# A gated recurrence: pairs of nearby tokens multiplied in blocks of 32 by 32, and the next unit's beginning spread over the levels

### What is the reference?

```python
bcum = jnp.cumsum(gi, axis=2)                       # gi = log f, f the gate; k = 1 - f
o_inter = jnp.einsum('bhtk,bhkv->bhtv', qi * jnp.exp(bcum), state)
rel = bcum[:, :, :, None, :] - bcum[:, :, None, :, :]
decay = jnp.exp(jnp.where(incl, rel, -jnp.inf))
scores = jnp.einsum('bhtk,bhsk,bhtsk->bhts', qi, ki, decay)
o_intra = jnp.einsum('bhts,bhsv->bhtv', scores, vi)
...
state = state * jnp.exp(blast[:, :, 0, :, None]) + jnp.einsum(
    'bhsk,bhsv->bhkv', ki * jnp.exp(blast - bcum), vi)
```

### What does the change do?

The levels below 32 tokens, and the diagonal, are multiplied only within blocks of 32 by 32, four per tile, each in its own group of 32 columns of TensorE and all into one bank; they are masked into a narrow tile `near` and put into the scores at the end, by four copies of ScalarE. The two upper levels are multiplied as the half blocks that count (two of 32 by 32, one of 64 by 64) and copied into the scores with no mask. Scores have two buffers instead of three and are zeroed once per layer. Of the next unit's beginning one piece is placed per level, from level 0 on; the end of the last unit starts at level 2; the filler runs in every level, with its modulation ahead of its projections, and at 1.1 instead of 1.2 pieces per level in layer 1.

```diff
+SMALL, BLOCK = 5, 32
...
+def pieces_of(u, lv):
+
+    if lv < SMALL:
+        return [(at, at) for at in range(0, P, BLOCK)], BLOCK
+    n = 1 << lv
+    return [(at + n * u.d, at + n * (1 - u.d)) for at in range(0, P, 2 * n)], n
...
 def tensor_level_pairs(k, pe, st):
...
-    for use, i0, i1 in st.banks:
-        wait_drained(k, pe, use)
-        for i in range(i0, i1):
-            done = k.nc.tensor.matmul(k.bank[use.bank][:, (i - i0) * P:(i - i0 + 1) * P], st.x[:, i * P:(i + 1) * P],
-                                      st.x[:, i * P:(i + 1) * P], start=True, stop=True)
-        done.then_inc(k.full[use.bank].sem, k.full[use.bank].mark(pe, use.full))
+    wait_drained(k, pe, use)
+    pieces, n = pieces_of(u, lv)
+    for i in range(m.tiles):
+        for key, query in pieces:
+            done = k.nc.tensor.matmul(k.bank[use.bank][key:key + n, i * n:(i + 1) * n], st.x[:, i * P + key:i * P + key + n],
+                                      st.x[:, i * P + query:i * P + query + n], start=True, stop=True,
+                                      tile_position=(0, key))
+    done.then_inc(k.full[use.bank].sem, k.full[use.bank].mark(pe, use.full))
...
 def tensor_same_pairs(k, pe, st):
...
+    for i in range(m.tiles):
+        for at in range(0, P, BLOCK):
+            tokens = slice(i * P + at, i * P + at + BLOCK)
+            done = k.nc.tensor.matmul(k.bank[use.bank][at:at + BLOCK, i * BLOCK:(i + 1) * BLOCK], u.keys[:, tokens],
+                                      u.buffers["q"][:, tokens], start=True, stop=True, tile_position=(0, at))
...
 def vector_level_masked(k, dve, st):
...
+    k.nc.vector.copy_predicated(halves(u.near[:, 0:n, :]), mask,
+                                halves(k.bank[use.bank][:, 0:n * BLOCK].rearrange("p (n t) -> p n t", n=n))).then_inc(
+        k.drained[use.bank].sem, k.drained[use.bank].mark(dve, use.empty))
...
+def vector_level_far(k, dve, st):
...
+    for left, (key, query) in reversed(list(enumerate(reversed(pieces)))):
+        k.nc.vector.tensor_copy(
+            u.scores[key:key + n, 0:m.tiles * P].rearrange("p (n t) -> p n t", t=P)[:, :, query:query + n],
+            k.bank[use.bank][key:key + n, 0:m.tiles * n].rearrange("p (n t) -> p n t", t=n)).then_inc(
+            k.drained[use.bank].sem, k.drained[use.bank].mark(dve, use.empty - left))
...
+def scalar_near_spread(k, act, st):
...
+    for at in range(0, P, BLOCK):
+        act.activation(u.scores[at:at + BLOCK, 0:m.tiles * P].rearrange("p (n t) -> p n t", t=P)[:, :, at:at + BLOCK],
+                       u.near[at:at + BLOCK, 0:m.tiles, :], ACT.Copy).then_inc(on.sem, on.mark(act, u.id))
...
         def between(n):
-            if n + 1 < len(units):
-                yield from self.begin(*units[n + 1])
-            if n:
-                yield from self.end(*units[n - 1])
+
+            begin = self.begin(*units[n + 1]) if n + 1 < len(units) else iter(())
+            end = None
+            for lv in range(LEVELS):
+                piece = list(next(begin, []))
+                if lv >= 2 and n:
+                    end = end or self.end(*units[n - 1])
+                    for _ in range(1 if lv < 4 else 2):
+                        piece += next(end, [])
+                yield piece
 
         def filler_of(hc):
+            yield from beside[hc]()
             if hc + 1 < HGH:
                 yield from self.project(hc + 1)
-            yield from beside[hc]()
...
-            if lv == 2 * (n % 2) and n < len(units):
+            if lv == 0 and n < len(units):
                 others = between(n)
-            for _ in range(2):
-                yield next(others, [])
-            if n % 2 or lv >= 2:
-                owed += 1.5 if self.sides == 2 else 1.2
-                while owed >= 1:
-                    owed -= 1
-                    yield next_piece(filler)
+            yield next(others, [])
+            owed += 1.5 if self.sides == 2 else 1.1
+            while owed >= 1:
+                owed -= 1
+                yield next_piece(filler)
```

More of the change, by code:

```diff
@@ L67, in gla_masks @@
 def gla_masks():
-    s, t = np.arange(P)[:, None], np.arange(P)[None, :]
-    out = np.zeros((2, LEVELS + 1, P, P), np.float32)
-    for lv in range(LEVELS):
+    key, query = np.arange(P)[:, None] % BLOCK, np.arange(BLOCK)[None, :]
+    out = np.zeros((P, 2, SMALL + 1, BLOCK), np.float32)
+    for lv in range(SMALL):
         m = 1 << lv
[L74 to L77, removed]
+        same = key // (2 * m) == query // (2 * m)
+        out[:, 0, lv] = same & (key // m % 2 == 0) & (query // m % 2 == 1)
+        out[:, 1, lv] = same & (key // m % 2 == 1) & (query // m % 2 == 0)
+    out[:, :, SMALL] = (key == query)[:, None]
     return out
@@ L91, in constants @@
     c["c_causal_neg"] = np.where(before, 0.0, -1e30).astype(np.float32)
-    c["c_gla"] = np.ascontiguousarray(gla_masks().transpose(2, 0, 1, 3))
+    c["c_gla"] = gla_masks()
     f32 = np.float32
@@ L324 @@
     "gla_sums", "gla_log_key", "gla_key_sums", "gla_gap_key", "gla_gap_query", "gla_decay", "gla_query", "gla_tile",
-    "gla_rest", "gla_rest_exp", "gla_in_exp", "gla_in_query", "gla_states", "gla_normed", "gla_out",
+    "gla_rest", "gla_rest_exp", "gla_spread", "gla_in_exp", "gla_in_query", "gla_states", "gla_normed", "gla_out",
     "swish_soft", "swish",
@@ L2668 @@
 Keys = namedtuple("Keys", "m u")
+Floor = namedtuple("Floor", "m u")
 LogSums = namedtuple("LogSums", "m u")
-SamePairs = namedtuple("SamePairs", "m u banks")
-SameMasked = namedtuple("SameMasked", "m u banks after")
-LogKeys = namedtuple("LogKeys", "m u banks")
+SamePairs = namedtuple("SamePairs", "m u use")
+SameMasked = namedtuple("SameMasked", "m u use free")
+LogKeys = namedtuple("LogKeys", "m u use")
 LevelDecays = namedtuple("LevelDecays", "m u lv x after")
 LevelQueries = namedtuple("LevelQueries", "m u lv x")
-LevelPairs = namedtuple("LevelPairs", "m u lv x banks")
-LevelMasked = namedtuple("LevelMasked", "m u lv banks before")
+LevelPairs = namedtuple("LevelPairs", "m u lv x use")
+LevelMasked = namedtuple("LevelMasked", "m u lv use before")
+LevelFar = namedtuple("LevelFar", "m u lv use")
+NearSpread = namedtuple("NearSpread", "m u masked")
 EndGaps = namedtuple("EndGaps", "m u kd after")
@@ L2726, in set_up @@
         k, l, at = self.k, self.l, AT_WORK + 54
-        self.gla = k.nc.alloc_sbuf_tensor_at(f"b{l}_gla", [P, 2, LEVELS + 1, P], U8, offset=ARENA + (at + 21) * 1024)
-        self.wide = place(k, f"b{l}_gla_wide", AT_WORK + 39, [2, LEVELS + 1, P])
+        self.gla = k.nc.alloc_sbuf_tensor_at(f"b{l}_gla", [P, 2, SMALL + 1, BLOCK], U8, offset=ARENA + (at + 21) * 1024)
+        self.wide = place(k, f"b{l}_gla_wide", AT_WORK + 39, [2, SMALL + 1, BLOCK])
+        self.near = [place(k, f"b{l}_near{i}", at + 21.5 + 0.75 * i, [ST + CT, BLOCK]) for i in range(2)]
         buffers = [place(k, f"b{l}_u{i}", at + 3 * i + (2 if i >= 7 else 0), [T2]) for i in range(11)]
-        self.keys, self.scores = buffers[0:3], buffers[3:6]
-        self.keys_free, self.scores_free = [after] * 3, [after] * 3
+        self.keys, self.scores = buffers[0:3], buffers[3:5]
+        self.keys_free, self.scores_free = [after] * 3, [after] * 2
         self.ex = [(b, after) for b in buffers[6:11]]
+        self.near_free = [after] * 2
         self.start = after
@@ L2742, in begin @@
         self.count += 1
-        u.f, u.keys, u.scores = u.buffers["fb"[d]], self.keys[n % 3], self.scores[n % 3]
-        u.n, u.keys_free = n % 3, self.keys_free[n % 3]
+        u.f, u.keys, u.scores, u.near = u.buffers["fb"[d]], self.keys[n % 3], self.scores[d], self.near[n % 2]
+        u.n, u.keys_free, u.scores_free = n % 3, self.keys_free[n % 3], self.scores_free[d]
         yield [Keys(self, u)]
+        yield [Floor(self, u)]
         yield [LogSums(self, u)]
[L2747 to L2752, removed]
+        use = k.banks.take()
+        yield [SamePairs(self, u, use)]
+        k.banks.give(use)
+        u.masked, u.scored = use, [(k.on["gla_spread"], u.id)]
+        yield [LogKeys(self, u, use), SameMasked(self, u, use, self.near_free)]
+        self.near_free = self.near_free[1:] + [[(k.on["gla_spread"], u.id)]]
     def decays(self, item):
@@ L2764, in pairs @@
         (hc, d), lv = item
[L2765 to L2769, removed]
+        use, x = self.k.banks.take(reads=2 if lv == SMALL else 1), self.work[item]
+        self.ex.append((x, [filled(self.k, use)]))
+        self.work[item] = use
+        return [LevelPairs(self, self.units[hc, d], lv, x, use)]
     def masked(self, item):
         (hc, d), lv = item
[L2773 to L2778, removed]
+        u, use = self.units[hc, d], self.work.pop(item)
+        self.k.banks.give(use)
+        if lv < SMALL:
+            before, u.masked = u.masked, use
+            return [LevelMasked(self, u, lv, use, before)]
+        u.scored.append(emptied(self.k, use))
+        far = [LevelFar(self, u, lv, use)]
+        return far + [NearSpread(self, u, u.masked)] if lv == SMALL else far
```

(227 more changed lines are left out.)

### What does the profiler show before the change?

The page is one execution under the profiler, slowest core; times in us unless marked ns, Lnnn a source line. Parts: engine busy times, 40 slices in busy tenths (PEclk is TensorE's granted clock), DMA queues, the critical chain, the costliest instruction groups (busy, mean ns, idle before and its releaser), DMA issues. The chain is left out here.

```text
span 4201.7 us, 54042 instructions
## 1 busy us (share of the span) xinstructions
PE 3795.5 (90%) x21794; PEld 3180.0 (76%) x21794; DVE 1500.3 (36%) x2882; ACT 1431.8 (34%) x2476; POOL 1373.8 (33%) x1212
## 2 busy tenths in 40 slices
PE   8989999999899999887888788999977888778999
PEld 7767888887679887765777577888875677767887
DVE  3334422243253223434544444111142444443113
ACT  4344422343444223244332233211132533333222
POOL 3313444443144444110333122332322133333443
PEclk9999999999999999887888889999999888889999
DMA  3142223222322322100211411211112011111322
GB/s 120 57 135 83 98 91 100 91 71 71 122 100 91 103 98 81 62 21 1 76 50 56 151 51 37 69 66 61 66 36 67 16 41 31 41 41 56 105 91 71
DMA packets 312762, 301.56 MB, mean 72 GB/s; under 512 B 6794, under 2 KB 309956, under 8 KB 312004
## 3 DMA queue, kind: packets, MB, share of 16 engines
q1 hardware_dynamic: 312036, 297.85, 21.6%
q10 hardware_dynamic: 480, 0.26, 0.0%
HBM read 293.90 MB, written 2.10 MB: 70 GB/s over the span
## 5 line engine op out<-in xcount | busy, mean ns | idle before, releaser
L545 POOL TENSOR_TENSOR w_lo<-w_raw,w_hi 128x512 fp32r<-128x512 f32 (+1 forms) x928 | 1096.3, 1212 | 2320.6 <-ACT w_hi L186 2320.6
L707 PE MATMUL banks<-b_h,w_hi 128*128 128x512 f32 (+1 forms) x1728 | 629.3, 364 | 8.0 <-DVE b_h L2198 6.3
L708 PE MATMUL banks<-b_h,w_hi 128*128 128x512 f32 (+1 forms) x1728 | 613.3, 355 | 0.0
L709 PE MATMUL banks<-b_h,w_lo 128*128 128x512 f32 (+1 forms) x1728 | 613.2, 355 | 0.0
L186 ACT ACTIVATE w_hi<-w_raw 128x1024 fp32r<-128x1024 f32 (+1 forms) x480 | 421.5, 926 | 386.7 <-PE banks L709 297.3
L707 PE MATMUL banks<-a_h,w_hi 128*128 128x512 f32 (+1 forms) x1312 | 510.4, 389 | 4.8 <-POOL w_lo L545 4.8
L709 PE MATMUL banks<-a_h,w_lo 128*128 128x512 f32 (+1 forms) x1312 | 506.5, 386 | 0.0
L708 PE MATMUL banks<-a_h,w_hi 128*128 128x512 f32 (+1 forms) x1312 | 502.3, 383 | 0.0
L707 PEld LDWEIGHTS banks<-b_h,w_hi 128*128 128x128 f32 x1728 | 338.0, 196 | 61.2 <-ACT b_h L186 11.9
L708 PEld LDWEIGHTS banks<-b_h,w_hi 128*128 128x128 f32 x1728 | 337.7, 195 | 49.4 <-issue 2.3
L709 PEld LDWEIGHTS banks<-b_h,w_lo 128*128 128x128 f32 x1728 | 337.2, 195 | 47.8
(11 more groups left out here) (339 smaller groups left out, 6974.3 us busy)
## 6 DMA issues: line engine op xcount, KB each, us to landing
w_raw<-w_in SPq DMA_DIRECT2D x48, 1024.0 KB, 5.2
w_raw<-w_mod SPq DMA_DIRECT2D x48, 1024.0 KB, 5.3
w_raw<-w_up SPq DMA_DIRECT2D x44, 1024.0 KB, 5.0
w_raw<-w_ffn_in SPq DMA_DIRECT2D x40, 1024.0 KB, 5.1
w_raw<-w_in SPq DMA_DIRECT2D x40, 512.0 KB, 3.7
w_raw<-w_down SPq DMA_DIRECT2D x16, 1024.0 KB, 4.8
w_raw<-w_ffn_out SPq DMA_DIRECT2D x16, 768.0 KB, 4.1
w_raw<-w_ffn_out SPq DMA_DIRECT2D x16, 640.0 KB, 3.8
```

The lines of the kernel that those rows point to most:

```text
L545: pool.engine.tensor_tensor(slab.home[1][:, flat], k.raw[slab.n % 2][:, flat], slab.home[0][:, flat].bitcast(F32), ALU.subtract).then_inc( ...
L707: nc.tensor.matmul(out, w_hi, x_hi, start=first, stop=False)
L708: nc.tensor.matmul(out, w_hi, x_lo, start=False, stop=False)
L709: return nc.tensor.matmul(out, w_lo, x_hi, start=False, stop=last)
```

### How fast was the old version?

| | |
|---|---|
| median of 3 runs | 4196.85 us |
| the profiled execution's own time | 4202.97 us |
| its span in the trace | 4201.7 us, 54042 instructions |
| TensorE (PE) busy | 3795.5 us, 90% |
| VectorE (DVE) busy | 1500.3 us, 36% |
| ScalarE (ACT) busy | 1431.8 us, 34% |
| GpSimd (POOL) busy | 1373.8 us, 33% |
| the levels' products (line 3076) | 1120 matmul instructions, 174.1 us busy, from 2012 to 3721 us |

### Did it help?

The kernel now needs 0.92% less time.

The changed kernel took 4162.35 us (median of 4 runs, 4159.65 to 4165.78) against 4199.18 us beside it: a ratio of 0.9908, 95% interval [0.9884, 0.9933], so about 37 us less. The forecast was 4155 us, with a range of 4085 to 4225 us.

A forecast was written before the change was run, and what follows sets the result against it. TensorE was taken as having the most work in the two recurrences, though not binding alone; 17 us from products plus 20 us from waits made 37 us, and a few more from filler gave 4155 us, range 4085 to 4225 us.

The forecast's parts named there:

- cheaper products: In both recurrences, 1280 TensorE instructions of about 190 us become 4320 small ones of about 173 us: 17 us less.
- shorter waits: In both recurrences, spread beginnings remove waits for keys and part of the issue gaps: about 35 us, of which 20 taken.
- a few more: A few more us gained, beyond the 37 us sum, from filler that now runs in every level.
- The price of a small product: On TensorE in the recurrences, estimated at 40 ns per instruction, from modulation products at 84 ns with weight loads at 30 ns.
- The step that failed: In the recurrences, the 17 us saved on products lie on a path that is TensorE's for about three quarters of the time.
- VectorE doesn't set the end: In the recurrences, VectorE loses masked copies and ScalarE gains four small copies per direction; neither sets the end.
- The waits that were to stay: At a unit's end, turn and sums, and states and outputs, still follow directly, so waits of 26.9 and 17.6 us stay.
- The way to the other side: Small products don't overlap, issue-bound at about 60 ns: 259 us, 69 more; kernel near 4245 us; chance of slower 0.20.

### Why the total was right and its reasons were not

The time was forecast well, 4155 us against 4162.35 us, but as a sum of 17 us from cheaper products, 20 us from shorter waits and "a few more" from the filler. Over the whole kernel the first term is nothing, and the new order by itself brought 44 us. That the two errors offset each other is luck. **The main cause of the gain is the new order of work**: with whole tiles of 128 by 128 as before and only the new order, the kernel took 4158.48 us (0.9896 of before, [0.9876, 0.9916]); with the small blocks and the old order it took 4199.35 us (0.9996, [0.9983, 1.0009]).

- **The price of a small product** was put at 40 ns per instruction. It was 76.3 us / 3680 = 21 ns, busy time over both layers. The levels' products fell from 174.1 to 76.3 us and the diagonal's from 30.6 to 10.8 us, so these groups became 117.6 us cheaper, not 17. TensorE's whole busy time in the two recurrences fell by only 56.6 us (42.9 and 13.7 us), with other matmuls slower beside them.
- **The step that failed** is the next: that time taken from TensorE's products is time off the path, "for about three quarters of the time" (the sum even took all 17 us). Over the whole kernel none of it was: the small blocks in the old order took 4199.35 us, against 4202.48 us of the kernel before beside them, with layer 0's recurrence 7.4 us shorter and layer 1's 6.2 us longer. One part turned into waits: in that run TensorE was busy in layer 0 for 43.1 us less and idle for 35.7 us more; what grew were its waits for ScalarE's copies ahead of the states' sums, for VectorE's states ahead of the outputs, and for VectorE's multiplication of the queries. It was said that VectorE doesn't set the end; in the changed kernel its multiplication of the queries ended 17.7 us of TensorE's waits in layer 0, where it had ended 0.4 us.
- **The other part was lost to the clock**, for which the sum had no term, though the trace before showed 0.80 in a stretch of layer 0. With less work on TensorE the granted clock of the recurrences fell from 0.86 to 0.78 and from 0.82 to 0.72, and in layer 1 unchanged matmuls of the next head's projection went from a mean of 303 to 376 ns. Multiplying the small products twice brought 4147.60 us, and three times 4156.74 us: up to 7360 matmul instructions without use cost nothing in the total, as the clock in layer 1 rose to 0.82 and 0.88, and its recurrence shrank from 328.4 to 316.7 and 306.1 us. The Trainium skill says in "TensorE: Matmul & The Clock Gate", section "What's actually happening", that the throttled state is the default and that activity releases it. These traces agree with it only in part: with the products three times, the same projections ran at a mean of 286 ns, but in the changed kernel TensorE stayed at 1.2 GHz for 30.7 us of layer 1 in which it was busy for 29.94 us. Why it stayed there is open.
- **The waits.** It was right that spread beginnings help, but the 20 us were too few, and the larger part was only named as "a few more": the filler in the first two levels of each head. The wait for the keys was taken as 5.3 us, from a stretch that begins at 2012 us; over both whole recurrences it was 29.0 us, and 11.9 us in the changed kernel. By itself the filler in every level took the kernel to 4174.78 us, the spread of beginnings and ends by itself to 4186.38 us; together, with the modulation placed first and whole tiles, to 4158.48 us, 37.7 us of it in layer 1. Before, TensorE was busy for 15.65 us of the first 25 us of layer 1's recurrence, at a clock of 0.61; with the new order for 24.11 us at 0.89. So the order gains twice: gaps are filled, and the clock is higher. In layer 0 it has a price as well: the modulation's waits for VectorE's copies grew from 7.7 us to 19.8 us with whole tiles and 32.4 us in the changed kernel.
- **The waits that were to stay**, in the end of a unit, stayed in part. In layer 0, for the states' sums 29.1 us before (mostly on ScalarE) and 24.9 us after (mostly on VectorE's copy); for the outputs 17.6 and 8.2 us.
- **The way to the other side**, small products bound by issue at 60 ns, did not come: the products in four column groups overlap, as each instruction lasted about 215 ns from start to end but took 21 ns of busy time.

Beside the new order, the blocks took 15.3 us from it in layer 1 (328.4 us with them, 313.1 us without) and gave 13.4 us in layer 0 (449.9 and 463.3 us). This is read from one trace of each; over the whole kernel the two can't be told apart (0.9908 and 0.9896, with intervals that overlap). How the blocks' loss divides between waits and clock is open: no run here held the clock and changed the work.

### What carries over to other kernels?

Before counting busy time that a change takes off the busiest engine as gain, ask in each stretch what ends that engine's waits; if it is another engine's chain, shorter work becomes a longer wait, and on TensorE it may lower the granted clock for everything beside it. Independent work placed into the gaps, above all at the start of a stage, was worth more here than cheaper work between them. A cheap test tells which case it is: do the suspected work twice and see whether the time grows. Where the clock moves with it, as here, a time that doesn't grow shows only that the added work paid for itself, not that the work is off the path.

### What was not expected of the hardware?

Small products in four column groups went by at about 11 ns per instruction when the engine was given enough of them. One burst of the run with the products three times (start, us, line, count) holds 96 matmul instructions, each about 197 ns from start to end, within 1.03 us:

```profile
3413.20 1.03 PE L3095 MATMUL banks<-b_u 128*32 128x32 f32 x96
```

And the granted clock can differ by almost a factor of two between stretches that look equally busy: 24.33 of 25 us at 0.57 in the changed kernel, and 24.33 of 25 us at 1.00 with the new order and whole tiles.
